# A hybrid decoder trunk on one core: an interleaved recurrence core, an expert scatter of rounded halves, and first-mixer projections as three products of rounded parts

**Profiler page.** One profiled execution on the slowest core, in us unless ns is written; L12 is line 12 of the kernel. 1 busy time (PEld: TensorE's weight loads), 2 busy tenths in 40 slices (PEclk: granted clock), 3 DMA queues, 4 the chain that ended last, 5 costly groups with the idle time before them and its releaser, 6 DMA issues.

```text
span 1809.2 us, 24417 instructions
## 1 busy us (share of the span) xinstructions
PE 1708.7 (94%) x10202; PEld 1455.3 (80%) x10202; DVE 1219.5 (67%) x1398; ACT 856.9 (47%) x958; POOL 22.0 (1%) x31
## 2 busy tenths in 40 slices
PE   7999888898799999999998999999999999999996
PEld 5778777668799999879887888888888888888884
DVE  2245545445678776465447888888888888888883
ACT  2314010114444443124445676676667676676662
POOL 0000000000000001000000000000000000000000
PEclk9899999999899999999997999999999999999999
DMA  4332010054425646936343998888989898888970
GB/s 195 140 133 100 1 47 1 1 233 186 164 81 202 229 148 212 257 138 272 140 157 151 367 355 343 341 337 337 354 317 368 315 359 343 338 338 335 354 277 27
DMA packets 37667, 406.86 MB, mean 225 GB/s; under 512 B 5040, under 2 KB 5040, under 8 KB 8240
## 3 DMA queue, kind: packets, MB, share of 16 engines
q1 hardware_dynamic: 33712, 390.74, 56.7%
q0 software_dynamic: 2688, 9.44, 1.8%
q10 hardware_dynamic: 1152, 5.06, 0.7%
HBM read 394.74 MB, written 10.49 MB: 224 GB/s over the span
## 4 chain that ended last, share of the span: by engine, by line
PE 81%; DVE 9%; DMA 4%; ACT 3%; issue 2%; POOL 0%; DVEq 0%; ACTq 0%; POOLq 0%
PE ps L1118 17%; PE ps L1120 17%; PE ps L1119 17%; PE ps L1133 9%; DMA s_w<-arena 4%; PE ps L1144 3%; DVE arena L2066 2%; PE ps L1679 2%; PE ps L1700 2%; PE ps L1251 1%; PE ps L1246 1%; PE ps L1238 1%; PE ps L1388 1%; PE ps L1725 1%; PE ps L1333 1%
## 5 line engine op out<-in xcount | busy, mean ns | idle before, releaser
L2377 DVE TENSOR_TENSOR ring_rounded<-ring,arena_rounded 128x2048 fp32r<-128x2048 f32 x132 | 298.1, 2286 | 52.0 <-ACT arena_rounded L1039 51.5
L1119 PE MATMUL ps<-ring_rounded,arena_rounded 128*128 128x512 f32 x704 | 277.2, 394 | 0.0
L1118 PE MATMUL ps<-arena_rounded 128*128 128x256 f32 (+1 forms) x720 | 245.3, 341 | 11.6 <-DVE h_rounded L2033 7.4
L1039 ACT ACTIVATE arena_rounded<-ring 128x2048 fp32r<-128x2048 f32 x132 | 247.4, 1909 | 0.0
L1120 PE MATMUL ps<-arena_rounded,ring_rounded 128*128 128x256 f32 x736 | 208.5, 283 | 0.0
L1118 PEld LDWEIGHTS ps<-arena_rounded 128*128 128x128 f32 x720 | 136.4, 189 | 27.8 <-issue 9.3
L1119 PEld LDWEIGHTS ps<-ring_rounded,arena_rounded 128*128 128x128 f32 x704 | 132.4, 188 | 29.6
L1081 ACT ACTIVATE arena<-ps 128x256 f32<-128x256 f32 x88 | 33.9, 385 | 243.8 <-PE ps L1120 243.8
L1133 PE MATMUL ps<-h,ring 128*128 128x256 f32 x640 | 140.2, 381 | 0.0
L1120 PEld LDWEIGHTS ps<-arena_rounded,ring_rounded 128*128 128x128 f32 x736 | 139.7, 190 | 0.0
L1119 PE MATMUL ps<-ring_rounded,h_rounded 128*128 128x512 f32 x352 | 138.8, 394 | 0.0
(11 more groups left out here) (364 smaller groups left out, 3531.0 us busy)
## 6 DMA issues: line engine op xcount, KB each, us to landing
ring<-moe_dram SPq DMA_DIRECT2D x88, 2048.0 KB, 7.6
ring<-moe_dram SPq DMA_DIRECT2D x88, 1024.0 KB, 7.3
ring<-dense_dram SPq DMA_DIRECT2D x31, 2048.0 KB, 7.9
ring<-ffn_dram SPq DMA_DIRECT2D x11, 3072.0 KB, 10.6
s_w<-arena POOLq DMA_DIRECT2D x16, 512.0 KB, 11.2
ring<-s_w SPq DMA_DIRECT2D x4, 2048.0 KB, 13.5
ring<-s_k SPq DMA_DIRECT2D x32, 128.0 KB, 15.2
x<-x_dram ACTq DMA_DIRECT2D x1, 1024.0 KB, 5.2
```

What stands on the lines that cost most here:

```text
L1039: act.activation(high_part, words, ACT.Copy).then_inc(S("weights_high"), 1)
L1118: pe.matmul(out, rows, high_part, start=start, stop=False, skip_group_check=True)
L1119: pe.matmul(out, rows, low_part, start=False, stop=False, skip_group_check=True)
L2377: dve.tensor_tensor(rest, words, in_float32(high_part), ALU.subtract).then_inc(S("weights_low"), 1)
```

**Starting point.**

| what | value |
|---|---|
| median of 3 runs | 1808.96 us (1808.61 to 1810.88) |
| profiled execution, its own time | 1810.98 us |
| its span in the trace | 1809.2 us |
| TensorE matmuls busy | 1708.7 us (94%) |
| VectorE busy | 1219.5 us (67%) |
| ScalarE busy | 856.9 us (47%) |
| chain that ended last | TensorE 81%, VectorE 9%, DMA 4%, ScalarE 3% |
| low-rank columns and input projections | about 20 to 144 us of the span |
| core (scores, inversion, attention, solving) | about 163 to 347 us |
| output projection | about 381 to 408 us |
| experts | about 960 to 1790 us |

**Computes.**

```python
def hgrn2_mix(p, lb, onorm_g):
    q, f_raw, i, g = jnp.split(p, 4, axis=-1)
    ...
    o = hgrn2_chunkwise(q, log_f, k, i...)          # gated linear recurrence, 4 heads of 128
    return rmsnorm(o, onorm_g).reshape(...) * jax.nn.silu(g)

def rwkv7_scan(r, decay, k, v, kk, a):              # delta rule, 8 heads of 64
    def step(state, inp):
        sa = jnp.einsum('bhvk,bhk->bhv', state, -kk_t)
        state = (state * d_t[:, :, None, :] + sa[..., None] * (kk_t * a_t)[:, :, None, :]
                 + v_t[..., None] * k_t[:, :, None, :])
        return state, jnp.einsum('bhvk,bhk->bhv', state, r_t)
    ...

def ab_mixer(h, w_in, w_out, ...):
    p = (h @ w_in).astype(jnp.float32)              # w_in: 1024 x (2048 + 1696)
    y_a = hgrn2_mix(p[..., :HG_COLS], ...)
    y_b = rwkv7_mix(p[..., HG_COLS:], ...)
    return jnp.concatenate([y_a, y_b], axis=-1) @ w_out

def moe_swiglu(h, router, w13, w2):
    top_v, top_i = lax.top_k(t @ router, TOP_K)     # 2 of 8 experts
    ...
    for e in range(N_EXPERTS):
        out = out + gates[:, e:e + 1] * swiglu(t, w13[e], w2[e])
    return out

def reference(x, mem, ...):
    for layer in range(DEPTH):                      # DEPTH = 2
        x = x + (ab_mixer if layer % 2 == 0 else s5_mixer)(rmsnorm(x, ...), ...)
        x = x + cross_attention(rmsnorm(x, ...), mem_n, ...)
        x = x + (swiglu if layer % 2 == 0 else moe_swiglu)(rmsnorm(x, ...), ...)
    return rmsnorm(x, final_norm_g)
```

**Modification.** Three parts go in together. (1) The first mixer's low-rank columns, seven input chunks and two output chunks are computed as three products of rounded parts: ScalarE rounds a quarter of a chunk at a time into one of four buffers of 1024 words, VectorE writes the rest in place, and the normed rows (and later the mixed rows) are split likewise; the memory's norm moves behind the first chunk. (2) In the core, an inversion level is cut into `products` and `corrections` and an attention level into `att` and `apply`, and these alternate; the first level takes its matrices directly from the masked scores instead of correcting an identity; corrections use four banks instead of two; the key projection `kv0_1` is done in two halves at other places; the right side is formed before the solve. (3) The expert output is scaled by its slot's gate, split into high and low, and scattered by a rounded one-hot matrix.

```diff
...
-        order = []
-        levels = [("level", i) for i in range(LEVELS + 2)]
+        order, i = [], 0
         for c in range(2):
             order.append(("scores", c))
+            if c:
+                order.append(("kv", 1))
             for l in range(LEVELS):
-                order.append(("invert", c, l))
-                if levels:
-                    order.append(levels.pop(0))
-                if l == 3 and c == 0:
-                    order.append(("kv", 1))
-            order.append(("solve", c))
-        assert not levels
+                more = i <= LEVELS + 1
+                order += [("products", c, l)] + [("att", i)] * more + [("corrections", c, l)] * (l > 0) + [("apply", i)] * more
+                i += 1
+            order.append(("right side", c))
+            if c == 0:
+                order.append(("kv", 0))
+            order += [("solve", c), ("out", c)]
         for step in order:
             if step[0] == "scores":
                 for head in range(8):
@@ -355,30 +363,32 @@
                 if step[1] == 0:
                     for m in range(2):
                         use_bank(f"bkn{m}", 4 + m)
-            elif step[0] == "invert":
...
+                    use_bank(f"V{c}_{l}_{g}", 4 + g if c and l > 1 else g)
+            elif step[0] == "corrections":
+                c, l = step[1:]
                 for g in range(2):
                     if l < LEVELS - 1:
-                        use_bank(f"dX{c}_{l}_{g}", 2)
-                    use_bank(f"dY{c}_{l}_{g}", 3)
-            elif step[0] == "level":
+                        use_bank(f"dX{c}_{l}_{g}", 0 if g else 2)
+                    use_bank(f"dY{c}_{l}_{g}", 1 if g else 3)
+            elif step[0] == "att":
                 for b in range(2 if step[1] <= LEVELS else 1):
                     use_bank(f"att{step[1]}_{b}", 4 + b)
                 if step[1] == LEVELS + 1:
...
+        early_chunks = [("w_r", "r"), ("w_k", "k"), ("w_v", "v"), ("w_q", "q"), ("w_f", "f"), ("w_i", "i"), ("w_g", "g"),
+                        ("wout0", "out_0"), ("wout1", "out_1")]
+        early_first = {name: 4 * i for i, (name, _) in enumerate(early_chunks)}
+        early_freed, own_count = [], 0
+        for name, banks in early_chunks:
+            for part in range(4):
+                if part == 3 or (part == 1 and name != "w_i"):
+                    early_freed.append(is_filled(f"{banks}{part // 2}"))
+                else:
+                    own_count += 1
+                    early_freed.append((S("early_used"), own_count))
+
+        def early_granule(n):
+
+            name, part = early_chunks[n // 4][0], n % 4
+            slot = place[name][0]
+            if name == "w_i":
+                high_part = early_high[n % 4].rearrange("p (k n) -> p k n", k=2)
+                at = lambda a: a.rearrange("p (k n) -> p k n", k=KT)[:, 2 * part:2 * part + 2, :]
+            else:
+                high_part = early_high[n % 4].rearrange("p (k n) -> p k n", k=KT)
+                at = lambda a: a.rearrange("p (k n) -> p k n", k=KT)[:, :, part * P:(part + 1) * P]
+            return high_part, at(ring[:, slot, 0:DENSE]), at(ring_rounded[slot][:, 0, 0:DENSE])
+
         def in_float32(a):
             return a.bitcast(F32)
...
+            def round_early(name, parts):
+                for n in (early_first[name] + part for part in parts):
+                    high_part, words, _ = early_granule(n)
+                    if n % 4 == 0:
+                        act.wait_ge(*arrived(name))
+                    if n >= 4:
+                        act.wait_ge(*early_freed[n - 4])
+                    act.activation(high_part, words, ACT.Copy).then_inc(S("early_high"), 1)
...
+            def project_early(w, rows_high, ready=None):
+
+                names = dict(early_chunks)[w]
+                for block_ in range(4):
+                    n, name, i = early_first[w] + block_, f"{names}{block_ // 2}", block_ % 2
+                    if i == 0:
+                        wait_bank_free(pe, name)
+                    pe.wait_ge(S("early_low"), n + 1)
+                    high_part, _, low_part = early_granule(n)
+                    for k in range(KT):
+                        if ready and block_ == 0:
+                            ready(k)
+                        last = three_products(bank(name)[:, i * T:(i + 1) * T], high_part[:, k, :], low_part[:, k, :],
+                                              rows_high[:, k, :], h_rounded[:, k, :], start=(k == 0), stop=(k == KT - 1))
+                    last.then_inc(filled(name) if i else S("early_used"), 1)
+
+            def project_tokens_early(w, rows_high):
...
-            norm_sum("norm_mem", 4)
-            pe.wait_ge(S("norm_scaled"), KT)
-            w = ring[:, place["w_lora"][0], 0:KT * 160].rearrange("p (k n) -> p k n", k=KT)
-            pe.wait_ge(*arrived("w_lora"))
+            pe.wait_ge(S("lora_low"), 1)
+            w_high, w_low = (a.rearrange("p (k n) -> p k n", k=KT) for a in (lora_high, lora_low))
             for name, i, c0, c1 in (("wd_ad", 0, 0, 32), ("wd_ad", 1, 32, 64), ("gd", 0, 64, 160)):
                 for k in range(KT):
-                    last = pe.matmul(bank(name)[0:c1 - c0, i * T:(i + 1) * T], w[:, k, c0:c1], h[:, k, :], start=(k == 0), stop=(k == KT - 1))
+                    if (name, i) == ("wd_ad", 0):
+                        pe.wait_ge(S("in_low"), k // 2 + 1)
+                    last = three_products(bank(name)[0:c1 - c0, i * T:(i + 1) * T], w_high[:, k, c0:c1], w_low[:, k, c0:c1],
+                                          in_high[:, k, :], h_rounded[:, k, :], start=(k == 0), stop=(k == KT - 1))
                 if (name, i) != ("wd_ad", 0):
                     last.then_inc(filled(name), 1)
-            project("w_r", "r", h)
-            project("w_k", "k", h)
+            project_early("w_r", in_high)
+            norm_sum("norm_mem", 4)
+            project_early("w_k", in_high)
             pe.wait_ge(S("smallw_loaded"), 16)
             pe.wait_ge(S("low_rank_in"), 1)
             low_rank("z", 0, 32, lw)
             low_rank("a", 1, 32, la)
             pe.wait_ge(S("low_rank_in"), 2)
             low_rank("rg", 2, 96, lg)
-            project("w_v", "v", h)
+            project_early("w_v", in_high)
             pe.wait_ge(S("kk_squared"), 1)
             head_sums("kk", tC)
-            project("w_q", "q", h)
-            project("w_f", "f", h)
-            project_tokens("w_i", "i", h)
-            project("w_g", "g", h)
+            project_early("w_q", in_high)
+            project_early("w_f", in_high)
+            project_tokens_early("w_i", in_high)
+            project_early("w_g", in_high)
             pe.wait_ge(S("bonus_in"), 4)
             head_sums("bonus", tC)
             for c in range(2):
@@ -1224,19 +1328,24 @@
                             last = pe.transpose(bank(name)[:, n * P:(n + 1) * P], src[:, n, 0:C], ident)
                         last.then_inc(filled(name), 1)
 
...
-            def invert(c, l):
+            def products(c, l):
 
                 if l == 0:
                     pe.wait_ge(S("A_copied"), 8 * (c + 1))
+                if l == 1:
                     pe.wait_ge(S("XY_ready"), c + 1)
                 for g in range(2):
                     name = f"V{c}_{l}_{g}"
                     wait_bank_free(pe, name)
-                    if l:
+                    if l > 1:
                         pe.wait_ge(*was_read(f"dY{c}_{l - 1}_{g}"))
                     for i in range(4):
-                        last = pe.matmul(bank(name)[:, i * P:(i + 1) * P], Am[:, 4 * g + i, :], Y[:, 4 * g + i, :], start=True, stop=True)
+                        right = Y[:, 4 * g + i, :] if l else ident
+                        last = pe.matmul(bank(name)[:, i * P:(i + 1) * P], Am[:, 4 * g + i, :], right, start=True, stop=True)
                     last.then_inc(filled(name), 1)
+
+            def corrections(c, l):
+
...
+            def corrections(c, l):
+
                 for g in range(2):
...
+                    if l > 1:
+                        pe.wait_ge(*was_read(f"dX{c}_{l - 1}_{g}"))
...
-            project("wout0", "out_0", h)
-            project("wout1", "out_1", h)
+            project_early("wout0", h_high, lambda k: pe.wait_ge(S("y_low"), k // 2 + 1))
+            project_early("wout1", h_high)
...
             def turn_gates(i):
                 if i:
-                    pe.wait_ge(S("gates_copied"), i)
+                    pe.wait_ge(S("gates_copied"), 2 * i)
                 for c in range(2):
-                    last = pe.transpose(ps[3][:, c * P:(c + 1) * P], Gg[:, c, :], ident)
+                    pe.transpose(ps[3][:, c * P:(c + 1) * P], Gs[:, c, :], ident)
+                for c in range(2):
+                    last = pe.matmul(ps[3][:, T:T + 1], Gg[:, c, :], ones[:, 0:1], start=(c == 0), stop=(c == 1))
                 last.then_inc(S("gates_turned"), 1)
 
             def scatter(i, pieces):
```

(181 more changed lines are left out.)

138 lines of the change are left out of this document (84 added, 54 removed).

**After the run.** The kernel now needs 2.8% less time.

The changed kernel took 1759.05 us (median of 4 runs, 1758.79 to 1761.58) and the kernel before, beside it on the same chip, 1809.92 us. The ratio is 0.9719 (95% interval 0.9702 to 0.9736), 50.9 us or 2.8% off. The profiled execution has a span of 1757.0 us, against 1809.2 us before.

The account below looks back on a forecast made before the run. TensorE bounds projections and experts; the core is a chain between TensorE and VectorE. Projections 14, core about 30 and experts about 9 us gave 53 us off, 50 taken after in-order queue losses: 1759 us, range 1741 to 1779.

Parts of the forecast that it names:

- the core of the first mixer: First mixer, between projections and output: a chain passing between TensorE and VectorE, to get about 30 us shorter in sum.
- VectorE's masks would hide behind TensorE's attention products: Core levels: in the new order the masks hide behind TensorE's work, 2 us for each of some seven levels.
- The later levels: Core levels after those with attention: each was to lose about 0.8 us.
- The first levels: The two first inversion levels in the core: they lose their corrections, about 4 us each.
- The key projection around the solve: Core: the split key projection fills the waits around solving and scores, 5 us.
- Projections: First mixer's input and output projections: rounded products in place of float32 ones, 14 us net gain.
- A chunk: First mixer's projections: a chunk of 32 falls from 13.8 to 11.4 us, 2.4 us less.
- The first product: Start of the projections: halving normed rows and low-rank weights delays it by about 4 us.
- 7 had been allowed: Projections: 7 us of stalls, as VectorE's subtractions let each chunk arrive only just in time.
- The head sums of the squared kk: Input projections: the earlier square of kk was to gain about 3 us.
- The subtractions for cross attention's first weights: Behind the first mixer: moved behind the additions to x, they were to cost about 2 us.
- Experts: Expert scatters: eight groups of float32 matmuls become sixteen rounded ones, net 1.2 us each, about 9 us.

**Why the prediction was right.**

The forecast was 1759 us, in a range of 1741 to 1779 us, and the kernel took 1759.05 us against 1809.92 us before. The main cause is the core of the first mixer: from its first scores to the first head sum behind it TensorE took 184.38 us before and 152.26 us after, 32.1 us less, and with the core alone put back the kernel took 1792.8 us.

**What in the core gives the gain.** The forecast said that VectorE's masks would hide behind TensorE's attention products, 2 us in each level. The mechanism held and the size was low: a level fell from 11.85 to 8.93 us, and TensorE now runs through it without a gap. Its 40 matmuls had been put at about 9.8 us, and they take 8.93 us, 0.22 us each. The later levels, without attention, fell from 7.28 to 6.25 us, 1.0 us each where 0.8 had been forecast. The forecast gave all of that to the new order. The runs showed two waits. With the corrections put back directly behind the products, a level took 10.71 us and the kernel 1764.7 us; with both halves of the corrections put back into one pair of banks, 10.11 us and 1779.4 us; with both, 11.88 us and 1781.8 us. So order and banks together hold 22.2 of the 32.1 us. Alternation without the second pair keeps a long wait, since VectorE has the attention's masks and distances to do before it frees the banks.

**The first levels: this step was wrong.** The forecast took about 4 us off each of the two first levels, because they lose their corrections. A first level fell only from 12.09 to 10.60 us, 1.5 us; in the first chunk a wait of 1.26 us for two copies of the identity went too. The 16 matmuls are gone, but three passes of VectorE over 1024 columns, 1.15 to 1.24 us each, stand in their place. TensorE waits for them, and at 164 to 166 us, right behind that wait, its granted clock was 0.50, so that the attention's use took 3.58 us instead of 1.79 us. This half clock alone is 1.8 of the 2.5 us that were missing. With full first levels in the new order there was neither the wait nor the half clock: the two first levels, with the copies of the identity, were 1.8 us shorter together than the short ones, and the kernel took 1756.3 us, which does not differ clearly from the change.

**The key projection around the solve: near in the sum, in part by luck.** Forecast 5 us, measured 6.2 us: from the end of the first chunk's levels to the second chunk's first products it was 18.06 us, and is 25.90 us with 14.06 us of key projection in it, so 11.84 us. But about 2.8 of the 6.2 us are not filled waits. The first chunk's solving ran at half clock before (granted clock 0.50 from 266 to 272 us) and at full clock after; its three pieces took 3.05, 2.02 and 2.69 us before, and 1.98 us (the first piece at full clock, from the second chunk), 1.19 and 1.76 us after. About 3.4 us remain for the waits, which no run tested by themselves. With the identity's copies (1.26 us) and the first levels (1.5 us each) the 6.2 us make 10.5 us, and 9.9 us are what the core kept with order and banks put back.

**Projections.** Forecast 14 us net, measured 13.6 us (10.3 us up to the scores and 3.3 us in the output projection). A chunk takes 11.5 us (the chunk `w_k`, 48.8 to 60.3 us) against 13.8 us. The first product came 3.8 us later (forecast 4). VectorE was busy for 39.2 us from 80 to 134 us (forecast about 42) and TensorE sat idle for 4.7 us, almost all before the chunk `w_i`, whose first matmuls then ran at half clock (granted clock 0.88 from 109 to 122 us), so that it took 12.7 us: about 6 us in all, where 7 had been allowed. Two terms were further off and nearly cancel. The head sums of the squared kk, with the wait ahead of them, fell from 7.2 us (3.60 us of waiting, 3.58 us of matmuls at a granted clock of 0.66 from 85 to 90 us) to 1.5 us, 5.6 us where the forecast had 3; and the memory's norm, moved behind the first chunk, now costs TensorE about 3.4 us (45.3 to 48.8 us) that no term had. So the close net is in part luck. The subtractions for cross attention's first weights (`wq0_0`) stand in the chain behind the last addition to x (3.49 us) and cost 1.5 us. The Trainium skill, "VectorE: DVE Perf Modes", section on the TRN2 errata, times a float32 tensor_tensor of N columns at (N + 151) / 0.96 ns; for 1024 columns that is an estimate of 1224 ns, and the trace agrees with 1221 ns. The Trainium skill, "FP8 and Floating Point Precision", "TensorE Precision Notes", has true float32 take four passes through the array; the trace agrees roughly, with 432 ns for a float32 matmul of 256 columns and about 119 ns for a rounded one, a ratio of 3.6.

**Experts: too high.** Forecast 9 us, measured 5.4 us from the first gathered rows to the last sum of squares. TensorE does set the pace there, and the scatter's saving did reach the end. But an expert gained 1.0 us and not 1.2 us: each of its two groups of scatters fell from 1.73 to 0.94 us of TensorE, by the starts of the matmuls around them, and the gate column costs about 0.4 us, as the forecast had it; where the last 0.2 us went stays open. Seven such gains make 7.0 us. The last expert's scatter, which nothing hides, lost: it waits for the split of its output (2.2 us of idle time before it, 1.2 us before the change) and then runs at half clock (0.21 us a matmul), so that wait and scatter took 6.0 us instead of 5.1 us, where the forecast had counted a gain of 1.2 us. With the float32 scatter put back an expert took 101.74 us and the kernel 1765.3 us, a time too scattered to decide by itself.

**What was not foreseen.** The second chunk's output was formed at half clock (granted clock 0.50 from 298 to 302 us), so that the stretch from the second right side to the first head sum took 13.7 us instead of 11.1 us, some 2.7 us lost of what the levels had won. So the clock took from the core and gave to it: 1.8 us in each short first level and 2.7 us here against 2.8 us at the first chunk's solving. Between cross attention and the experts 1.8 us came that no term had. So the core brought 2.1 us more than forecast, the projections 0.4 us less, the experts 3.6 us less; the terms had made 53 us, of which 3 us were taken off for losses not named, and 50.9 us came. The total is closer than its terms, the first levels above all.

**What to carry to other kernels.**

When two chains share in-order engines, count the buffers between them before and after the interleaving: the new order was worth 1.8 us a level and a second pair of PSUM banks 1.2 us, and the order without the banks left half of the core's gain unused (16.4 of 32.1 us). A matmul saved on a chain is worth little if elementwise passes on another engine take its place, and the gap that they open (3.4 us here) may be followed by a lower clock, as here: compare the chain's length, not the count of instructions. Before a stretch's gain is put down to an edit, compare the granted clock of its pieces on both sides: here about 2.8 us of a 6.2 us gain was the clock. Where TensorE is busy throughout, a float32 matmul replaced by rounded ones brings its difference almost in full (1.0 of 1.2 us an expert). Where the split parts come from a busy VectorE, its long instructions may do better behind the subtractions that TensorE waits for; no run tried this.

**What the runs showed of the hardware.**

A VectorE reciprocal of 512 columns took 3.35 us, 4.9 times an addition of the same width (0.69 us); two of them stood in front of the subtractions that TensorE starved for.

TensorE's granted clock fell to 0.50 somewhere in the core in every kernel, and where it fell moved with the edits:

- In the first level of the first chunk it fell in all kernels with the short first level, right after a stretch in which TensorE did nothing (3.44 us in the change, and then 0.50 from 164 to 166 us). With full first levels, and in the two kernels with the old core, TensorE had no such gap and the clock stayed at 1.00 there.
- While the first chunk was solved it was 0.50 in the kernel before (266 to 272 us) and with the core put back (256 to 262 us), and 1.00 in the others.
- While the second chunk's output was formed it was 1.00 in the kernel before, with the core put back, with the order of corrections and attention put back, and with order and banks put back; it fell to half in the change, with the banks alone put back, with full first levels, and with the float32 scatter put back.

How busy TensorE had been ahead does not sort the last two cases. It had been busy for 18.07 of 22 us (240 to 262) ahead of the first chunk's solving in the kernel before, where the clock fell. Ahead of the second chunk's output it had been busy for 19.42 of 22 us (269 to 291) in the change and for 23.83 of 31 us (283 to 314) with the banks put back, where it fell, and for 20.21 of 26 us (310 to 336) in the kernel before, where it did not. Why it fell there stays open, and no run was made for it. With the same core, the stretch at half clock behind the core ended at about 303 us in the change and at about 310 us with the float32 scatter put back, which cost the latter 2.4 us.
